# Nine row buffers of the front phases kept for the closing loop, and filled before it begins

## What was changed

The ring of nine buffers is allocated for the whole kernel, and the closing loop takes it as its places 0 to 8 (rotated so that row 352 falls on place 0), with seven new buffers as places 9 to 15. The last `choose` issues rows 352 to 360 too, each as its buffer comes free. The closing loop issues only places 9 to 15 for its first group, and then goes on in pairs of groups. The waits count the earlier fills of the nine semaphores. The look ahead in all other phases stays at two rows.

```diff
-        self.ring = t.sb("ring", [P, RING, 2 * D])
+        self.ring = whole.sb("ring", [P, RING, 2 * D])
...
-    def pool(self, pool, n):
+    def pool(self, pool, n, last=False):
...
-        for i in self._next("pool", min(self.granted + AHEAD, self.total) - self.at["pool"]):
+        end = self.total + RING if last else min(self.granted + AHEAD, self.total)
+        for i in self._next("pool", end - self.at["pool"]):
...
-            mix.pool(pool, upto(0, 10))
+            mix.pool(pool, upto(0, 10), tt == XT - 1)
...
-        ring = t.sb("big_ring", [P, BIG, 2 * D])
+        more = t.sb("more_ring", [P, BIG - RING, 2 * D])
+        ring = [mix.ring[:, (done + k) % RING, :] if k < RING else more[:, k - RING, :] for k in range(BIG)]
...
-        full = [t.sem(f"big_row_full{i}") for i in range(BIG)]
+        full = [mix.full[(done + k) % RING] if k < RING else t.sem(f"big_row_full{k}") for k in range(BIG)]
+        rounds = [(done + k) // RING + 1 if k < RING else 1 for k in range(BIG)]
...
-            def group(count, at, hf):
+            def group(count, at, hf, held=0):
...
-                for k in range(BIG):
+                for k in range(held, BIG):
...
-            pairs = (last - first) // 2
+            group(0, slice(done, done + BIG), 0, RING)
+            pairs = (last - first - 1) // 2
...
-                        dve.wait_ge(full[k], (g + 1) * 16)
+                        dve.wait_ge(full[k], (g + rounds[k]) * 16)
...
-                        pe.wait_ge(full[k], (g + 1) * 16)
+                        pe.wait_ge(full[k], (g + rounds[k]) * 16)
```

More of the change, by code:

```diff
@@ L1608, in mix_rest @@
         ident, done = cst["ident"], mix.at["pe"]
-        assert done % BIG == 0 and set(mix.at.values()) == {done}
+        assert done % BIG == 0 and mix.at == {"pool": done + RING, "dve": done, "act": done, "pe": done}
         stage = t.sb("stage", [P, 2, BIG], I32)
-        ring = t.sb("big_ring", [P, BIG, 2 * D])
+        more = t.sb("more_ring", [P, BIG - RING, 2 * D])
+        ring = [mix.ring[:, (done + k) % RING, :] if k < RING else more[:, k - RING, :] for k in range(BIG)]
         dots, acts, weights = (t.sb("big_" + n, [P, BIG]) for n in ("dots", "acts", "weights"))
         diag = t.sb("big_diag", [P, BIG, P])
-        full = [t.sem(f"big_row_full{i}") for i in range(BIG)]
+        full = [mix.full[(done + k) % RING] if k < RING else t.sem(f"big_row_full{k}") for k in range(BIG)]
+        rounds = [(done + k) // RING + 1 if k < RING else 1 for k in range(BIG)]
         staged, issued, dotted, gelued = t.sem("staged"), t.sem("issued"), t.sem("big_dotted"), t.sem("big_gelued")
@@ L1641, in group @@
                     pool.sem_inc(issued, 1)
-                    pool.indirect_dma_start(ring[:, k, :], None, dram["expert_uv"], row).then_inc(full[k], 16)
-            pairs = (last - first) // 2
+                    pool.indirect_dma_start(ring[k], None, dram["expert_uv"], row).then_inc(full[k], 16)
+            group(0, slice(done, done + BIG), 0, RING)
+            pairs = (last - first - 1) // 2
             with pool.Fori(0, pairs) as i:
                 for hf in range(2):
-                    group(i * 2 + hf, bass.ds(i * (2 * BIG) + (done + hf * BIG), BIG), hf)
-            if (last - first) % 2:
-                group(2 * pairs, slice(done + 2 * pairs * BIG, done + (2 * pairs + 1) * BIG), 0)
+                    group(i * 2 + (hf + 1), bass.ds(i * (2 * BIG) + (done + (hf + 1) * BIG), BIG), 1 - hf)
+            if (last - first - 1) % 2:
+                group(2 * pairs + 1, slice(done + (2 * pairs + 1) * BIG, done + (2 * pairs + 2) * BIG), 1)
         @block.vector
@@ L1659, in _ @@
                     for k in range(BIG):
-                        dve.wait_ge(full[k], (g + 1) * 16)
-                        dve.tensor_tensor_reduce(out=ring[:, k, 0:D], in0=ring[:, k, 0:D], in1=xn[:, tt, :], scale=1.0,
+                        dve.wait_ge(full[k], (g + rounds[k]) * 16)
+                        dve.tensor_tensor_reduce(out=ring[k][:, 0:D], in0=ring[k][:, 0:D], in1=xn[:, tt, :], scale=1.0,
                                                  scalar=0.0, op0=ALU.mult, op1=ALU.add,
@@ L1697, in _ @@
                             mm = pe.matmul(acc[:, n * 512:(n + 1) * 512], diag[:, k, :],
-                                           ring[:, k, D + n * 512:D + (n + 1) * 512],
+                                           ring[k][:, D + n * 512:D + (n + 1) * 512],
                                            start=False, stop=False, skip_group_check=True)
```

## The computation

```python
def peer(xn, w_pq, sub_keys, expert_u, expert_v):
    q = (xn @ w_pq).reshape(B, L, PEER_HEADS, 2, PEER_HALF)
    s = jnp.einsum('blhpc,hpkc->blhpk', q, sub_keys)
    sv, si = lax.top_k(s, PEER_TOPK)                   # 16 best of 128 keys, twice
    ...
    experts = i1 * N_KEYS + i2                         # 8 heads x 16 experts a token
    gates = jax.nn.softmax(cv, axis=-1)
    ...
    h = jnp.einsum('ped,pd->pe', expert_u[eb], xb)
    return jnp.einsum('pe,ped->pd', jax.nn.gelu(h) * gb, expert_v[eb])
```

## Where the time went without the edit

| | before |
|---|---|
| three runs, us | 2112.36, 2106.11, 2112.71 |
| the profiled execution's own time, us | 2107.64 |
| its span, us | 2105.7 |
| mean granted TensorE clock, share of full speed | 0.877 |
| TensorE / VectorE / ScalarE / GpSimd busy | 77% / 61% / 29% / 31% |
| all gathers, MB, share of the 16 DMA engines over the span | 536.90, 63.2% |
| closing loop, 1884 to 1984 us: DMA share, GB/s | 1.01, 420 |
| end of `choose`, 1600 to 1668 us: DMA share, GB/s | 1.01, 418 |
| between them, 1668 to 1684 us: DMA share, GB/s | 0.28, 116 |

### One profiled run, no edit

The page is one execution under the profiler, slowest core; times in us unless marked ns, Lnnn a source line. Parts: engine busy times, 40 slices in busy tenths (PEclk is TensorE's granted clock), DMA queues, the critical chain, the costliest instruction groups (busy, mean ns, idle before and its releaser), DMA issues. The chain is left out here.

```text
span 2105.7 us, 20076 instructions
## 1 busy us (share of the span) xinstructions
PE 1630.1 (77%) x6227; PEld 1004.9 (48%) x6227; DVE 1274.8 (61%) x2916; ACT 611.2 (29%) x1673; POOL 653.4 (31%) x526
## 2 busy tenths in 40 slices
PE   7968856898588986869458779867778756887877
PEld 6668734677255543757235557523333222332332
DVE  4246744126699547899587566977666544555553
ACT  2122232112255423233447413322323211111111
POOL 0000000002133324344144334433444264545551
PEclk9959985599799998989778889989999989999998
DMA  4200000235799978576578799879999799999996
GB/s 160 85 1 1 1 31 0 70 135 224 295 395 389 394 277 331 223 297 256 213 275 327 277 377 394 343 328 422 421 421 417 328 413 421 420 420 420 421 421 282
DMA packets 88213, 596.31 MB, mean 283 GB/s; under 512 B 11269, under 2 KB 14469, under 8 KB 16953
## 3 DMA queue, kind: packets, MB, share of 16 engines
q0 software_dynamic: 73728, 536.90, 63.2%
q1 hardware_dynamic: 13240, 57.46, 7.5%
q10 hardware_dynamic: 1152, 0.81, 0.1%
HBM read 593.04 MB, written 2.10 MB: 283 GB/s over the span
## 5 line engine op out<-in xcount | busy, mean ns | idle before, releaser
L200 POOL DMA_INDIRECT ring<-in_expert_uv,idx x352 | 451.8, 1284 | 1210.9 <-DVE gates L1441 503.8
L291 PE MATMUL acc<-ring,diag 128*128 128x512 f32 x1120 | 550.8, 641 | 122.6 <-ACT diag L274 114.9
L243 DVE CUSTOM_DVE_ANT_0 ring<-ring,y 128x1024 f32<-128x1024 f32 x352 | 419.9, 1222 | 120.6 <-DMA ring<-in_expert_uv,idx 118.9
L291 PEld LDWEIGHTS acc<-ring,diag 128*128 128x128 f32 x1120 | 220.5, 204 | 405.7 <-issue 403.8
L1697 PE MATMUL acc<-big_ring,big_diag 128*128 128x512 f32 x640 | 313.9, 649 | 101.9 <-ACT big_diag L1684 101.8
L1661 DVE CUSTOM_DVE_ANT_0 big_ring<-big_ring,y 128x1024 f32<-128x1024 f32 x160 | 195.7, 1226 | 184.2 <-DMA big_ring<-in_expert_uv,stage 184.2
L1697 PEld LDWEIGHTS acc<-big_ring,big_diag 128*128 128x128 f32 x640 | 129.2, 207 | 286.5 <-issue 152.9
L1642 POOL DMA_INDIRECT big_ring<-in_expert_uv,stage x160 | 198.5, 1241 | 177.1 <-PE acc L1697 144.6
L265 ACT ACTIVATE acts<-dots 128x2 f32<-128x2 f32 x176 | 35.6, 202 | 394.7 <-DVE dots L243 332.1
L1495 PE MATMUL key_banks<-xnT,w_blocks 128*128 128x256 f32 x512 | 119.4, 388 | 1.6 <-DVE xnT L1540 1.6
L1495 PEld LDWEIGHTS key_banks<-xnT,w_blocks 128*128 128x128 f32 x512 | 98.2, 196 | 18.4 <-issue 3.3
(11 more groups left out here) (310 smaller groups left out, 1942.4 us busy)
## 6 DMA issues: line engine op xcount, KB each, us to landing
w_blocks<-in_w_in SPq DMA_DIRECT2D x18, 1024.0 KB, 8.5
w_blocks<-in_w_pq SPq DMA_DIRECT2D x16, 1024.0 KB, 5.7
w_blocks<-in_w_out SPq DMA_DIRECT2D x8, 1024.0 KB, 6.9
ring<-in_expert_uv,idx POOLq DMA_INDIRECT x352, 9.9
big_ring<-in_expert_uv,stage POOLq DMA_INDIRECT x160, 27.3
h<-in_x SPq DMA_DIRECT2D x4, 512.0 KB, 6.4
keysT<-in_keysT SPq DMA_DIRECT2D x2, 1024.0 KB, 4.8
out<-h SPq DMA_DIRECT2D x4, 512.0 KB, 3.8
```

The lines of the kernel that those rows point to most:

```text
L200: pool.indirect_dma_start(self.ring[:, k, :], None, self.uv, row).then_inc(self.full[k], 16)
L243: dve.tensor_tensor_reduce(out=self.ring[:, k, 0:D], in0=self.ring[:, k, 0:D], in1=self.xn[:, tt, :], scale=1.0, scalar=0.0, op0=ALU.mult, ...
L291: mm = pe.matmul(self.acc[:, a * 512:(a + 1) * 512], self.diag[:, m % DRING, :], self.ring[:, k, D + a * 512:D + (a + 1) * 512], start=ins ...
```

## A guess before measuring

The prediction took the stream of rows, 2.49 us each, to bound the kernel here. A 13.0 us hole less 2.4 us for stores gives 10.6, perhaps 11.5; from about 2110 that gave 2099 us, range 2094 to 2106.

## On the chip

The edit hardly moved the run time (-0.32%).

| | before | after |
|---|---|---|
| median of 20 runs, us | 2110.94 | 2104.52 |
| lowest to highest, us | 2103.38 to 2118.08 | 2098.41 to 2109.36 |
| ratio, with its 95% interval | | 0.9968 (0.9958 to 0.9978) |
| profiled span, us | 2105.7 | 2097.0 |

The change makes the kernel 0.32% faster, between 0.22% and 0.42%. That is 4.6 to 8.9 us of 2110.9, and the prediction had forecast 11.

The account below looks back on a forecast made before the run.

Parts of the forecast that it names:

- Where the time is lost before: Between choosing phase and closing loop: 15.53 us between two dot products where an unbroken stream needs 2.49; 13.0 us lost.
- The seam ends near 1684.5 and the other seven rows are issued at once: After the choosing phase: GpSimd leaves the seam near 1684.5, issues seven rows from 1685.6, before the stream starves at 1697.
- the hole closes: At the seam: rows 352 to 360 feed the stream until about 1697, the other seven follow in time; 13.0 us lost before.
- The strongest way to the other side: At the seam: clearing semaphores waits for nine rows, engines restart behind about 1697, second hole; about 2115 us; slower 0.03.
- the mixed ring: In the closing loop: old and new buffers together stream a little slower, part of the case giving about 2115 us.
- The two stores take 2.4 us of the stream: At the seam: two output tiles stored at 1682.39 then share the stream, 1.2 us each, 2.4 us for both.
- The sum: Whole change: 13.0 us of hole less 2.4 for stores gives 10.6 us, perhaps 11.5 if old restart rows landed slower.

## Afterwards

### Why the prediction was right in its direction and half wrong in its reason

**The main cause.** The change gains because nine rows move in time in which the stream had stood still, and it gains only half of that, because GpSimd's drain at the end of the phase waits for just those rows. It took 16.64 us and ended 0.6 us after the last of them had landed; GpSimd was idle for 17.02 us behind its last issue, the stream ran dry, and a new hole opened behind the nine rows. With the drains left out of the changed kernel's seam, that idle time was 1.09 us, and the closing part, from the dot product of row 351 to that of row 511, took 402.69 us instead of 408.56; before the change it took 414.22. So of the 11.53 us that were to be had, the change brought 5.66 and the drains kept 5.87. Leaving the same drains out of the kernel before changed 414.22 to 413.91 us only.

**Where the time is lost before: right.** The prediction read 15.5 us between the last dot product of the choosing phase and the first of the closing loop where 2.5 would do, in a stretch bound by transfers. Once rows are issued ahead and nothing holds the seam, 11.5 us come back, 10.7 of them by row 364, where the stream carries the work again. The other 0.8 come behind it: in the changed ring sixteen rows take 39.80 us instead of 39.90.

**The seam ends near 1684.5 and the other seven rows are issued at once: wrong.** This is the step that failed. It took the end of the seam from the kernel before, where it came 1.4 us after TensorE's last product, and put it only a little later. But there the last row had landed at 1674.74 and GpSimd's drain had ended at 1679.27, both before that product (1680.99). In the changed kernel the seam ended at 1697.7, two microseconds after the ninth row had landed (1695.6). The conclusion that the hole closes fell with it.

**The strongest way to the other side: right in mechanism, wrong in its price.** The prediction named it: the seam waits for the nine rows in flight, all engines restart behind about 1697, and a second hole opens. It blamed the clearing of semaphores, and gave 2115 us. The clearing did not wait (without the drains it was left in, and the copy of the indices came 2.0 us after the start of the last issue); the drain did. Nor did the mixed ring stream slower (39.80 us a group against 39.90). And the time fell, for the new hole replaces the old one and does not come on top of it. Reckoned by rows: before the change 15.5 us lay between the dot products of rows 351 and 352, of which 6.2 until TensorE was done (1674.76 to 1680.99), 1.6 until GpSimd was through the seam (1682.61) and 7.7 until the first new row was there (1690.29). After it there are 2.1 us from the landing of row 360 to the end of the seam, and 9.1 until row 361 (an estimate: three rows of 2.49 us before 1714.28, so about 1706.8; the stores fall into this time): 11.2 us. The 4.3 us between them, and one row that was 1.0 us late in the kernel before, make up the 5.4 us by which row 364 comes sooner to within 0.1 us. What is gained is thus, for the most part, the wait for gelu, diagonal matrix and product of the last row, and it is the same with only four rows issued ahead (408.60) as with nine (408.56).

**The two stores take 2.4 us of the stream: about right, with a rest.** Without the drains, rows 357 and 358 came 2.1 and then 3.3 us behind the beat, and the lag stayed at 3.3. The stores moved in all of this time: from 1686.9 to 1699.2 their packets took 20.9% of the sixteen DMA engines, which is 2.6 us of each, and in 1695.5 to 1699.2, where the second step falls, still 21.2%. The other 0.7 us stay open. The kernel before has a step of 1.0 us with no store about: row 363 came 3.49 us after its neighbour. There fifteen of the row's sixteen parts had landed by 1717.70 and the last at 1718.68, and shortly before (1714.44) one packet of 16 KB of the queue that the profile calls "instruction" had held one DMA engine for 1.02 us. The kernel before without drains and the one with four rows ahead each show the same pair, a packet of 1.02 and 1.03 us and a row 1.2 and 1.1 us late behind it. The other two have the packet too, but a row only 0.3 us late (nine rows ahead) or none (nine rows, no drains). So the packet is the likely cause, but no run took it away.

The Trainium skill, "DMA: Bandwidth & Descriptors", section "Issuing engines are not separate DMA queues", says that transfers of all issuing engines interleave on the same sixteen DMA engines. The traces agree: the stores took 3.8 us from issue to landing where the stream had run dry, and 10.4 us where it was full.

**The sum.** 13.0 - 2.4 = 10.6 us was forecast with a hole that closes; 11.5 us was measured without the drains, 5.66 us with them. That the sum came so near to what the kernel without drains gained by row 364, 10.7 us, is partly luck: the lag was 0.9 us more than the 2.4 for the stores, and the kernel before had one row that was 1.0 us late, which the sum did not know. The predicted time, 2099 us, was 5.5 us below the measured 2104.52, about the 5.87 us that the drains cost. The measured time lay in the range of 2094 to 2106 all the same, because the range was wide enough for half of the gain to be missing; that is no sign that the mechanism was right.

### What to carry to other kernels

Work issued ahead across a boundary pays only if nothing at that boundary waits for it: look for drains, not only for the clearing of semaphores, and above all on the engine that issues the transfers. If a view of the profile shows only idle time there, look for the drain's own record. The end of a barrier read from a trace holds for what was in flight in that trace; before it is used for a changed kernel, ask what each wait in it would wait for now. And where a boundary drains the stream anyway, rows issued ahead gain only until they outlast the other engines' work; here four did as much as nine. In the kernel before, GpSimd's drains at the three boundaries before this one took 8.6, 17.2 and 13.3 us, each until after the last row had landed; what they cost there was not tried.

### What the runs showed of the hardware

A drain of GpSimd waits for indirect transfers that GpSimd has issued. With nine rows ahead it took 16.64 us and ended 0.6 us after the last landing; with four it took 14.21 us and ended 0.4 us after it, 4.0 us after TensorE was done. In the kernel before it took 17.74 us and ended 4.5 us after the last landing; why so much later is open. With nine rows ahead and no drains GpSimd was idle for 1.09 us. Where the last row lands before TensorE is done, leaving the drains out changed 414.22 to 413.91 us. It is the drain at the end of the phase that waits; the two behind the clearings took 0.04 us each. The clearing of semaphores, its own drain included, was not held up by six rows in flight: that drain was over 0.08 us after GpSimd's last issue had ended.

A row has landed only when the last of its sixteen parts has. In the kernel before one part of row 363 came 0.98 us behind the other fifteen and held up the whole row.
